# Norm of the last three token blocks run three rounds earlier, conv taps out of the weight ring, and 18 extra matrix products before the last scale weights

### What does this kernel compute?

```python
def layer(x, c, conv_buf, ...):
    mod = silu(c) @ w_ada + b_ada                       # shift, scale, gate, twice
    h = rmsnorm(x, g_norm1) * (1.0 + sc1) + sh1
    proj = h @ w_in + b_in                              # [u, v | ga, gb | gate logits]
    u, v = split(gelu(z)); v = layernorm(v)             # chunk_v is an output
    a = spatial_gating(u, v, w_s, b_s) @ w_pa + b_pa    # causal, 128-token chunks
    glu = ga * sigmoid(gb)
    cv = causal_depthwise_conv(glu, conv_buf)           # width 31, + conv_b
    bb = silu(layernorm(cv)) @ w_pb + b_pb
    merged = sigmoid(g_a) * a + sigmoid(g_b) * bb
    x = x + gt1 * (merged @ w_o)
    h = rmsnorm(x, g_norm2) * (1.0 + sc2) + sh2
    gate, up = split(h @ w_ffn_in)
    x = x + gt2 * ((silu(gate) * up) @ w_ffn_out)
    return rmsnorm(x, g_final)
```

### What does the change do?

All norm steps of blocks 2 to 4 stand about three GLU rounds earlier, and ScalarE's modulation stands one round behind VectorE's scaling instead of in the same round. The taps get an input of their own and a tile of their own, loaded by one transfer after panels 4 to 7, so the ring has 90 panels instead of 93; several tiles change places for that, and the order of the v rows follows them. The first tap spreads stand in rounds 21 and 22 (before: 29 and 30); staging stores and conv rounds stand one round earlier. The eight input pieces of blocks 0 and 1 are issued four by SyncE and four by ScalarE (before: six and two). TensorE gets 7 products of 128x128 by 512 ahead of the scale weights 6, 7 ahead of 7, and 4 behind them; they write a bank that nobody reads before it is overwritten.

```diff
-N1_SQUARE = {2: (8, 9), 3: (11, 12), 4: (15, 16)}
-N1_SUM = {2: 11, 3: 14, 4: 18}
-N1_ROOT = {2: 12, 3: 15, 4: 19}
-N1_SCALE = {13: (2, 0, 4), 14: (2, 4, 8), 16: (3, 0, 3), 17: (3, 3, 6), 18: (3, 6, 8), 20: (4, 0, 3), 21: (4, 3, 6), 22: (4, 6, 8)}
-N1_SAMPLE = 22
+N1_SQUARE = {2: (5, 6), 3: (8, 9), 4: (11, 12)}
+N1_SUM = {2: 8, 3: 11, 4: 15}
+N1_ROOT = {2: 9, 3: 13, 4: 17}
+N1_SCALE = {10: (2, 0, 3), 11: (2, 3, 6), 12: (2, 6, 8), 14: (3, 0, 3), 15: (3, 3, 6), 16: (3, 6, 8), 18: (4, 0, 3), 19: (4, 3, 6), 20: (4, 6, 8)}
+N1_SAMPLE = 21
-V_ORDER = [0, 1, 2, 3, 4, 5, 15, 16] + list(range(6, 15))
-CONV_G = {32 + i: i for i in range(8)}
-STAGE_AT = {26: 0, 27: 1, 28: 2, 29: 3, 34: 4, 35: 5}
+V_ORDER = [0, 1, 13, 14, 15, 16, 8, 9, 10, 11, 12, 6, 7, 2, 3, 4, 5]
+SPREAD_AT = {21: 0, 22: 1}
+CONV_G = {31 + i: i for i in range(8)}
+STAGE_AT = {25: 0, 26: 1, 27: 2, 28: 3, 33: 4, 34: 5, 39: 6}
...
-    TAPS = at("taps", [128, 128, 48], BF16, WOFF + (N_TAP % NRING) * 4096)
+    TAPS = at("taps", [128, 128, 48], BF16, OFF_RB + 4096)
...
+        def keep_warm(times):
+
+            e.wait_ge(v_xr, 16)
+            for i in range(times):
+                mm(bank(6), cols(N_GLU)[:, 0, 0:128], hT[:, 0, 0:512], 0, 0)
...
             if c == KC - 1:
                 second_products(5)
+            if c >= 6:
+                keep_warm(7)
             shift_scale(c)
...
+        keep_warm(4)
         first_products(7)
         second_products(7)
...
-        piece(0, 1)
-        piece(0, 3)
+        for b in range(2):
+            piece(b, 1)
+            piece(b, 3)
...
-            if n in N1_SCALE:
-                b, c0, c1 = N1_SCALE[n]
+            if n - 1 in N1_SCALE:
+                b, c0, c1 = N1_SCALE[n - 1]
                 for c in range(c0, c1):
                     modulate(b, c)
...
-            if n in (29, 30):
-                spread(n - 29)
+            if n in SPREAD_AT:
+                spread(SPREAD_AT[n])
...
         for n in range(4, 8):
             load(n)
+        e.dma_start(out=TAPS.rearrange("p g t -> p (g t)"), in_=wtap).then_inc(d_taps, 16)
         add_norm1(2)
         add_norm1(3)
+        add_norm1(4)
         e.wait_ge(a_h, 16)
         e.dma_start(out=XH, in_=hist).then_inc(d_hist, 16)
-        add_norm1(4)
...
-        e.dma_start(out=LVG, in_=ln_v_g.partition_broadcast(128)).then_inc(d_lv, 16)
-        e.dma_start(out=LVB, in_=ln_v_b.partition_broadcast(128)).then_inc(d_lv, 16)
+        e.dma_start(out=LVG, in_=ln_v_g.partition_broadcast(128)).then_inc(d_lvg, 16)
         fetch(6)
         fetch(7)
+        e.wait_ge(v_cvm, 2)
+        e.dma_start(out=LVB, in_=ln_v_b.partition_broadcast(128)).then_inc(d_lvb, 16)
```

More of the change, by code:

```diff
@@ L55 @@
 SDVE = 3
-N1_SQUARE = {2: (8, 9), 3: (11, 12), 4: (15, 16)}
-N1_SUM = {2: 11, 3: 14, 4: 18}
-N1_ROOT = {2: 12, 3: 15, 4: 19}
-N1_SCALE = {13: (2, 0, 4), 14: (2, 4, 8), 16: (3, 0, 3), 17: (3, 3, 6), 18: (3, 6, 8), 20: (4, 0, 3), 21: (4, 3, 6), 22: (4, 6, 8)}
-N1_SAMPLE = 22
+N1_SQUARE = {2: (5, 6), 3: (8, 9), 4: (11, 12)}
[3 more added lines that the diff above has]
+N1_SAMPLE = 21
 N1_BANK = (7, 6, 4, 5, 6)
 N1_COUNT = (8, 16, 17, 18, 19)
-V_ORDER = [0, 1, 2, 3, 4, 5, 15, 16] + list(range(6, 15))
-N_GLU, N_TAP, N_A, N_B, N_O = 0, 8, 19, 27, 47
-N_V = [11, 12, 13, 16]
-N_U = [14, 15, 17, 18]
-CONV_G = {32 + i: i for i in range(8)}
-STAGE_AT = {26: 0, 27: 1, 28: 2, 29: 3, 34: 4, 35: 5}
+V_ORDER = [0, 1, 13, 14, 15, 16, 8, 9, 10, 11, 12, 6, 7, 2, 3, 4, 5]
+N_GLU, N_A, N_B, N_O = 0, 16, 24, 44
+N_V = [8, 9, 10, 11]
+N_U = [12, 13, 14, 15]
+SPREAD_AT = {21: 0, 22: 1}
+CONV_G = {31 + i: i for i in range(8)}
+STAGE_AT = {25: 0, 26: 1, 27: 2, 28: 3, 33: 4, 34: 5, 39: 6}
 CONV_V = {1 + 2 * i: 8 + i for i in range(8)}
[L76 to L79, removed]
+N_A5 = 52
+N_IN = [48, 71]
+N_OUT = [63, 82]
+NPANEL = 90
 class Tick:
@@ L161, in build @@
     wada = din("wada", [128, 8, 2048])
+    wtap = din("wtap", [128, 6144])
     wp = din("wp", [NPANEL, 128, 2048])
@@ L234, in build @@
     AC1 = [at(f"acx{i}", [128, 512], F32, OFF_S + 8192 + i * 2048) for i in range(2)]
-    BRF = at("brf", [64, D], F32, OFF_RB + 8704)
-    BRT = at("brt", [64, D], BF16, OFF_RB + 12800)
+    BRF = at("brf", [64, D], F32, OFF_RC + 22528)
+    BRT = at("brt", [64, D], BF16, OFF_RC + 26624)
     ADAW = at("adaw", [128, 8, 2048], BF16, OFF_RC)
-    STG = [at(f"stg{i}", [128, 16, 144], BF16, OFF_RC + i * 4608 if i < 4 else OFF_RB + 16384 + (i - 4) * 4608) for i in range(8)]
+    STG = [at(f"stg{i}", [128, 16, 144], BF16, OFF_RC + i * 4608 if i < 4 else OFF_RB + (25600, 30208, 16384, 20992)[i - 4]) for i in range(8)]
     SIG = [at(f"sig{i}", [128, 512], BF16, OFF_RB + i * 1024) for i in range(2)]
-    GF = [at(f"gf{i}", [128, 160], F32, OFF_RB + 2048 + i * 640) for i in range(4)]
+    GF = [at(f"gf{i}", [128, 160], F32, OFF_RB + 2048 + i * 640 if i < 3 else OFF_S + 14592) for i in range(4)]
     CCF = at("ccf", [128, KC, 17], F32, OFF_S + 14592)
@@ L253, in build @@
     VR = [at(f"vr{i}", [128, D], F32, OFF_RD + i * 4096) for i in range(3)]
-    WSF = [at(f"wsf{i}", [128, 4, 128], F32, OFF_RB + 4608 + i * 2048) for i in range(2)]
-    CVO = [at(f"cvo{i}", [128, D], F32, OFF_RB + 22528 + i * 4096) for i in range(2)]
+    WSF = [at(f"wsf{i}", [128, 4, 128], F32, OFF_RC + 18432 + i * 2048) for i in range(2)]
+    CVO = [at(f"cvo{i}", [128, D], F32, OFF_RB + 4096 + i * 4096) for i in range(2)]
     LVG = at("lvg", [128, D], F32, OFF_RD + 12288)
-    LVB = at("lvb", [128, D], F32, OFF_RB + 18432)
+    LVB = at("lvb", [128, D], F32, OFF_RD + 12288)
     BT = [at(f"bt{i}", [128, KC, 128], F32, OFF_RD + 24576 + i * 4096) for i in range(2)]
@@ L311, in build @@
     d_gf = [sem(f"d_gf{i}") for i in range(KC)]; d_cbb = sem("d_cbb"); d_csd = [sem("d_csd0"), sem("d_csd1")]; d_cvt = sem("d_cvt"); d_ncs = sem("d_ncs")
-    d_wsf = sem("d_wsf"); d_lv = sem("d_lv"); d_cv = sem("d_cv")
+    d_wsf = sem("d_wsf"); d_lvg = sem("d_lvg"); d_lvb = sem("d_lvb"); d_taps = sem("d_taps"); v_cvm = sem("v_cvm"); d_cv = sem("d_cv")
     d_xr = [sem(f"d_xr{i}") for i in range(NST)]
@@ L803, in spread @@
         def spread(ic):
-            if ic % 5 == 0 and ic < 15:
-                n = N_TAP + ic // 5
-                e.wait_ge(d_w[n % NRING], d_w_at(n))
             if ic == 0:
+                e.wait_ge(d_taps, 16)
                 e.wait_ge(p_mask, 3)
@@ L853, in act_program @@
                 stage(STAGE_AT[n])
-            if n in (29, 30):
-                spread(n - 29)
+            if n in SPREAD_AT:
+                spread(SPREAD_AT[n])
             if n in CONV_G:
                 conv_round(CONV_G[n])
-        stage(6)
         stage(7)
@@ L1090, in conv_round @@
                 e.wait_ge(d_cbb, 16)
+                e.wait_ge(p_ws, 3)
                 for j in range(4):
@@ L1161, in conv_stats @@
             row_stats(CVT[:, p, :], 2 + p % 2, mvc[:, p, :]).then_inc(v_stc, 1)
-        n_vo = [0]
         def v_rows(i):
@@ L1170, in v_rows @@
             mean, r = mv[:, i % 2, 0:1], rstd[:, i:i + 1]
-            if i == 0:
-                e.wait_ge(p_ws, 3)
+            if tt == 1:
                 for j in range(4, KC):
                     e.wait_ge(d_gf[j], 16)
-            if tt == 9:
-                e.wait_ge(v_cvo, 2)
-            if tt == 11:
+            elif tt == 13:
+                e.wait_ge(d_xg[4], 16)
+                e.wait_ge(d_xg[5], 16)
+            elif tt == 15:
+                e.wait_ge(a_tw, 10)
+            elif tt == 8:
+                e.wait_ge(d_xg[6], 16)
+                e.wait_ge(d_xg[7], 16)
+            elif tt == 6:
+                e.wait_ge(a_tw, 16)
+            elif tt == 2:
                 e.wait_ge(d_cv, 32)
@@ L1181, in v_rows @@
                 return
-            if tt == 15:
-                for j in range(4, KC):
-                    e.wait_ge(d_xg[j], 16)
             n = seq.on(ts(CVO[tt - 15], vr, mean, r, ALU.subtract, ALU.mult))
@@ L1189, in v_output @@
         def v_output(step):
-            i = step // 2
+            i = step % 2
             if step == 0:
[L1192 to L1195, removed]
+                e.wait_ge(d_lvg, 16)
+                e.wait_ge(v_nb, 6)
+            if step < 2:
+                tt_(CVO[i], CVO[i], LVG, ALU.mult).then_inc(v_cvm, 1)
             else:
-                e.wait_ge(v_seq, n_vo[0])
+                e.wait_ge(d_lvb, 16)
                 tt_(CVO[i], CVO[i], LVB, ALU.add).then_inc(v_cvo, 1)
@@ L1213, in dve_program @@
                 v_rows(i - 1)
-            if 8 <= i < 12:
-                v_output(i - 8)
+            if i in (8, 9, 11, 12):
+                v_output((8, 9, 11, 12).index(i))
             if i in CONV_V:
@@ L1400, in load @@
             w = 128 * NJ if any(first <= n < first + KC for first in N_OUT) else 2048
[L1401 to L1404, removed]
+            e.dma_start(out=WR[n % NRING][:, 0:w], in_=wp[n][:, 0:w]).then_inc(d_w[n % NRING], 16)
         def free(n):
             m = n - NRING
```

(20 more changed lines are left out.)

### What did one profiled run look like?

The page is one execution under the profiler, slowest core; times in us unless marked ns, Lnnn a source line. Parts: engine busy times, 40 slices in busy tenths (PEclk is TensorE's granted clock), DMA queues, the critical chain, the costliest instruction groups (busy, mean ns, idle before and its releaser), DMA issues.

```text
span 1198.9 us, 19961 instructions; the slowest of 8 cores (1191.1 to 1198.9 us)
## 1 busy us (share of the span) xinstructions
PE 1133.8 (95%) x7084; PEld 625.2 (52%) x7084; DVE 573.2 (48%) x1086; ACT 410.2 (34%) x670; POOL 226.0 (19%) x296
## 2 busy tenths in 40 slices
PE   3698688999999999999999999999999999999996
PEld 1244346655555565655554545555555555555455
DVE  1634655678885444444444966222233222222498
ACT  3347534643333356542223764111100111111333
POOL 2024110123466000001115620100000000000443
PEclk9899888999999999999999999999999999999999
DMA  9894069711523211066666040811133221111034
GB/s 202 157 228 107 11 138 204 179 20 38 94 38 57 36 37 23 14 176 106 106 106 193 2 71 2 147 25 25 25 54 53 47 40 27 25 25 25 1 141 159
DMA packets 44584, 94.78 MB, mean 79 GB/s; under 512 B 21540, under 2 KB 24868, under 8 KB 43688
## 3 DMA queue, kind: packets, MB, share of 16 engines
q0 software_dynamic: 14688, 51.39, 25.8%
q1 hardware_dynamic: 26056, 36.09, 9.9%
q10 hardware_dynamic: 3744, 6.03, 1.4%
HBM read 129.28 MB, written 17.04 MB: 122 GB/s over the span
## 4 chain that ended last, share of the span: by engine, by line
PE 85%; DMA 5%; DVE 4%; ACT 3%; issue 3%; SPq 0%; POOL 0%; ACTq 0%; DVEq 0%; POOLq 0%
PE ps L374 79%; PE ps L525 5%; DMA xs<-xt 3%; PE ps L371 1%; DMA x<-xg 1%; DMA xg<-stg 1%; DVE xs L977 1%; ACT hT L756 1%; PE ps L520 1%; DVE x1b L980 1%; ACT L756 1%; DVE xm L977 0%; DVE ps L1031 0%; ACT sig L756 0%; SPq L1567 0%
## 5 line engine op out<-in xcount | busy, mean ns | idle before, releaser
L374 PE MATMUL ps<-hT,W 128*128 128x384 bf16 (+1 forms) x1600 | 325.7, 353 | 14.4 <-DVE hT L977 5.7
L374 PE MATMUL ps<-h,W 128*128 128x384 bf16 (+1 forms) x1760 | 325.0, 347 | 0.8 <-DVE act L977 0.8
L374 PEld LDWEIGHTS ps<-h,W 128*128 128x128 bf16 x1760 | 171.8, 98 | 152.0 <-issue 1.8
L374 PEld LDWEIGHTS ps<-hT,W 128*128 128x128 bf16 x1600 | 154.5, 99 | 148.6 <-issue 29.3
L977 DVE TENSOR_TENSOR act<-ps,sg 128x384 bf16<-128x384 f32 (+1 forms) x110 | 67.1, 611 | 234.1 <-PE ps L374 230.7
L1404 POOL DMA_DIRECT2D W<-wp x90 | 48.7, 546 | 677.2 <-PE ps L374 662.3
L756 ACT ACTIVATE sg<-ps 128x384 f32<-128x384 f32 (+1 forms) x110 | 58.6, 533 | 323.9 <-PE ps L374 323.6
L374 PE MATMUL ps<-act,W 128*128 128x384 bf16 (+3 forms) x968 | 163.1, 331 | 0.1
L374 PEld LDWEIGHTS ps<-act,W 128*128 128x128 bf16 x968 | 91.1, 98 | 72.9 <-issue 2.2
L980 DVE SCALAR_TENSOR_TENSOR x1b<-ps,modT,x1b 128x512 f32<-128x512 f32 (+3 forms) x128 | 77.5, 608 | 92.6 <-PE ps L374 92.3
L756 ACT ACTIVATE sgt<-ps,vecT 128x384 bf16<-128x384 f32 (+1 forms) x80 | 49.4, 624 | 150.9 <-PE ps L374 108.1
(11 more groups left out here) (124 smaller groups left out, 1057.1 us busy)
## 6 DMA issues: line engine op xcount, KB each, us to landing
W<-wp POOLq DMA_DIRECT2D x74, 512.0 KB, 8.6
W<-wp POOLq DMA_DIRECT2D x16, 352.0 KB, 4.2
xs<-xt SPq DMA_DIRECT2D x6, 768.0 KB, 13.4
xg<-stg ACTq DMA_DIRECT2D x8, 576.0 KB, 12.0
x<-xg SPq DMA_DIRECT2D x8, 576.0 KB, 8.1
x1b<-xt SPq DMA_DIRECT2D x3, 1536.0 KB, 17.8
adaw<-wada POOLq DMA_DIRECT2D x8, 512.0 KB, 35.3
x1b<-xt SPq DMA_DIRECT2D x2, 2048.0 KB, 18.5
```

The source lines that it names most:

```text
L374: return e.matmul(out, lhsT=lhsT, rhs=rhs, start=k == 0, stop=k == last)
```

### How fast was the old version?

| | |
|---|---|
| median of 3 runs | 1197.71 us (1196.42 to 1197.95) |
| profiled execution | 1200.01 us, span 1198.9 us on core 5 |
| spans of the 8 cores | 1191.1 to 1198.9 us |
| mean granted clock of the 8 cores | 0.981 to 0.988 |
| PE busy | 1133.8 us (95%) |
| DVE, ACT, POOL busy | 573.2, 410.2, 226.0 us |
| PE busy by stretch | 40 to 50 us: 7.89 of 10; 110 to 120: 6.60; 120 to 130: 6.43; 140 to 150: 3.62; 180 to 200: 14.30 of 20 |
| granted clock by stretch | 50 to 60 us: 0.69; 120 to 130: 0.77; 130 to 140: 0.88; 150 to 160: 0.69; 180 to 200: 0.74; from 60 to 120: 0.97 to 1.00 |

### Did it help?

Faster: a run takes 1.3% less time than it did.

The changed kernel takes 1182.06 us (median), the kernel before 1197.13 us in the same comparison: the ratio is 0.9874, with a 95% interval of 0.9854 to 0.9893. That is 15.1 us less. In some executions of any of these kernels the cores of one die run at a lower granted clock and take longer; ratios and differences here are of the others. The forecast was 1178 us, with 1169 to 1189 us as its range.

The account below looks back on a forecast made before the run. Where the change acts, TensorE was taken as the bound, standing still for the norm of blocks 2 to 4. Terms 14.3 - 2 + 4.5 + 3 = 19.8 us took 1197.7 to about 1178 us, range 1169 to 1189 us.

Parts of the forecast that it names:

- Idle time: GLU products, 108 to 200 us: 14.3 us of TensorE waits for normed blocks, sigmoids and sums removable, 2 us back for ScalarE.
- Clock: Stretches behind the waits, where granted clock falls to 0.77 and 0.69: slow products regain speed, adding 4.5 us of gain.
- The conv wait: First conv input: the 8.4 us wait stays, since store and use both move by one round.
- The start: Input loads and scale weights: evener split brings block 1 sooner, extra products cost 4.1 and 8.2 us; 3 us net gain.
- way to slower: Blocks 2 to 4 late beside the tap load, sigmoids queued, extra products costing 8.2 us: about 1205 us; slower given 0.03.

### Why the prediction held in sum and missed in two terms

**What the gain is.** The main cause is the earlier norm of token blocks 2 to 4. Before, TensorE's GLU products reached blocks 2 and 4 before these were ready. On the slowest core it waited, at 113 us, 2.4 us for the last modulation of block 2, at 126 us, 3.2 us for GpSimd's sums of block 4, and at 150 us, 5.7 us for the last scaled part of block 4. With the norm steps alone moved three rounds up in the old kernel, the time fell by 1.55% (ratio 0.9845, interval 0.9821 to 0.9868, from two executions), to about 1178 us. With the norm steps and the tap spreads put back in the changed kernel it stood at 1199 to 1200 us in eight of ten executions, with the old waits of 5.7, 3.2 and 2.4 us in place again. Everything gained lies in the middle stretch, from TensorE's products of scale weights 7 to its first product of v: 161.9 us before, 146.7 after, 143.2 with the norm change alone (means over the eight cores).

**Idle time, forecast 12.3 us: right.** The prediction counted 14.3 us of waits for normed blocks, sums and sigmoids as removable, and took back 2 us. On the slowest core they fell from 14.3 to 3.2 us; over the eight cores all of TensorE's waits in the middle stretch but those for transfers fell from 15.2 to 3.0 us, by 12.2 us. What is left are waits of TensorE for sigmoids and for GLU products.

**Clock, forecast 4.5 us: right as a mechanism, and of about that size.** The granted clock had fallen to 0.77 and 0.69 behind the waits; it is 1.00 from 60 to 150 us now, and 88 products take 14.77 us where 64 took 13.12 us. TensorE's busy time in the middle stretch fell from 139.2 to 134.4 us, though four of the extra products stand in it: 4.8 us, where 4.5 us had been forecast. The parts add up: 12.2 us of waits and 4.8 us of busy time gained, 1.9 us of conv wait lost, against the 15.2 us by which the stretch fell. The Trainium skill ("TensorE: Matmul & The Clock Gate", What's actually happening) says that the array runs at 1.2 GHz after idle time and at 2.4 GHz after sustained activity. This trace agrees: on the slowest core of the changed kernel the granted clock is 0.50, the lower level, from 160 to 170 us, where the conv wait ends, and 1.00 from 170 to 180 us, when TensorE is busy throughout.

**The conv wait, forecast unchanged: missed by 1.9 us.** This is TensorE's wait for the first conv input. Store and first use both moved by one round, so the distance was taken to be the same, and the wait too. It grew from 7.3 to 9.2 us on average over the cores. With the norm change alone it is 7.9 us, with all the other parts and the old norm 10.2 us, so the increase comes mostly with the other parts. Distance in rounds alone is not what sets this wait. On the slowest core of the changed kernel the first of four stores lands in 3.9 us, the first fetch is issued at 143.75 us, and it takes 21.2 us beside the later stores and four weight panels of the ring. On the slowest core with the norm change alone it is issued at 150.13 us and takes 13.1 us. Which part of the change made it slower wasn't isolated. When GpSimd held the panels back until that input was there, the wait at the first conv round was gone on all eight cores. Five of them didn't wait for conv input later either, waited 3.3 to 4.3 us for VectorE instead, and ended at 1169.5 to 1173.9 us. On the other three a wait of 8.7 to 13.2 us came at a later conv round, and the slowest core counts, so that kernel took 1188 us. The Trainium skill ("DMA: Bandwidth & Descriptors", Queues, rings and completion order) says that each DMA engine goes round-robin between the queues that have work, packet by packet. The rows of the changed kernel show that the engines were shared, though not in which order: from 140 to 170 us on the slowest core GpSimd's queue of weight panels (q0) held 50% of their time, SyncE's with the fetches (q1) 34% and ScalarE's with the stores (q10) 15%.

```profile
q0 software_dynamic: 576, 2.10, 50.3%
q1 hardware_dynamic: 6890, 2.09, 33.6%
q10 hardware_dynamic: 467, 1.86, 15.3%
```

**The start, forecast 3 us of gain: missed, 0.3 us.** It is the time until the products of scale weights 7, 57.8 us before and 57.5 us after, on average over the cores; in the old kernel with the norm change alone, whose start is the same as before, it was 56.9 us, so 0.3 us can't be told from nothing. Two effects cancelled. The products of scale weights 5 came forward from 50.1 to 46.2 us. The kernels with the even split of the input loads have 45.7 to 46.4 us there, those with the old split 49.5 and 50.1 us; the split is the likely cause, but it was not run alone. Then the 14 extra products that stand ahead of scale weights 7 took it back: the way from scale weights 5 to 7 grew from 7.8 to 11.3 us, and with the extra products alone taken out it was 8.3 us. So they cost 3.0 us, what 14 products cost at the pace of 12 in 2.75 us (3.2 us). They filled no wait for weights: the last weights were issued at 6.5 us and took 42.6 to 43.9 us, so they had landed at about 50 us, while the earliest core reads them at 55.2 us with the extra products and at 53.2 us without. Nor did they hold the clock up: it fell ahead of them on six of the eight cores, without them on seven, and in both kernels it is back at 1.00 on all eight cores by 56 us. These are the 13 products at 49.92 us (the last 7 of them extra; the clock comes back at about 54 us, so some of the extra ones still ran at the low level) and the 17 at 55.09 us (7 of them extra, at full speed) on the slowest core:

```profile
49.92 4.92 PE L376 MATMUL ps<-hT,W 128*128 128x512 bf16 x13 [0.42 <-DVE hT L992]
...
55.09 3.83 PE L376 MATMUL ps<-hT,W 128*128 128x512 bf16 x17
```

**What was not foreseen: the extra products hid another cost of the change.** Taken out alone, they made the kernel slower (1187.1 us). The tap load, now issued ahead of the norm sums, shares the DMA engines with the input pieces of blocks 2 to 4: the slowest piece took 30 to 38 us to land, 24 to 28 us with the tap load moved behind the sums. Without the products TensorE was 3 us earlier and ran into squares that waited for those pieces, with sigmoids and sums queued behind them; its waits in the middle stretch other than for transfers rose from 3.0 to 8.2 us on average over the cores. With the tap load moved and the products out, the kernel took 1179.6 us; with the tap load moved and the products in, 1181.6 us. The prediction had named late blocks beside the tap load, with sigmoids queued behind the squares, as its way to slower. The pieces were late, but in the changed kernel squares waited only 0.6 to 2.5 us, on four of eight cores. That the products' time kept TensorE behind the pieces was luck as far as the prediction goes: it had priced the products and the late blocks, and not that the one hides the other.

**The miss in sum.** The forecast gain was 19.8 us, the measured one 15.1 us. The start (2.7 us short) and the conv wait (1.9 us more instead of none) make 4.6 of these 4.7 us. The two terms that missed depend on transfers and on what TensorE would have waited for; the two that held are waits and slow products read straight from rows. The way to slower was put at about 1205 us; 8.2 us on top of 1197.7 us is 1206 us.

**What stays open.** The middle stretch is 3.5 us longer than with the norm change alone. Of these 1.3 us are the longer conv wait (9.2 against 7.9 us), 0.9 us other waits of TensorE (3.0 against 2.1 us; 2.4 us with the tap load moved behind the sums), and an estimated 0.9 us the four extra products behind scale weights 7 (4 at the speed of 12 in 2.75 us); none of the three was isolated by a run of its own. Nor was it tested what decides which cores meet the later conv wait when the panels are held: in six executions other cores ended above 1180 us from one to the next, and in one of them no core did.

### What carries over to other kernels?

Read which wait ends last at each first use of a block, and move the steps that make the block early by as many rounds as the waits ask for; here the idle time came back nearly in full, and the clock that was lost behind it too. A wait for a transfer does not keep its length when issue and use are moved together: ask what else is in flight in the new place. Filler products ahead of a load cost their full time here, since TensorE did not stand still there; compare the landing time of what it is said to wait for with the time of its first use, and test a removal together with whatever it might be hiding.

### What did the runs show of the hardware that was not expected?

- A transfer of one 1.5 MB tile, issued from GpSimd's queue, delayed the landing of the slowest of six input pieces on SyncE's queue, from 24 to 28 us after issue to 30 to 38 us, though it was issued at about the same time as they were (62.2 us, the pieces from 55 to 63 us). The transfer itself took 42 to 47 us to land, and 11 to 14 us when issued behind the sums.
- Cores of one chip that run the same program can part: with the weight panels of the ring held back until the first conv input was there, spans went from 1169.5 to 1188.3 us, against 1175.3 to 1181.0 us without, with the granted clock at 0.986 to 0.996. A core waited for conv input not at all or up to 13.2 us, and which cores ended late changed from one execution to the next.
- A fetch that was issued 6.4 us earlier (143.75 us against 150.13 us with the norm change alone, both core 0) let the conv round start 1.8 us later (165.40 against 163.56 us): it took 21.2 us instead of 13.1.
